# Attention output written in one run by VectorE, and put in token order by GpSimd

**Profile.** One profiled execution on the slowest core, in us unless ns is written; L12 is line 12 of the kernel. 1 busy time (PEld: TensorE's weight loads), 2 busy tenths in 40 slices (PEclk: granted clock), 3 DMA queues, 4 the chain that ended last, 5 costly groups with the idle time before them and its releaser, 6 DMA issues.

```text
span 1111.2 us, 20764 instructions; the slowest of 8 cores (1104.0 to 1111.2 us)
## 1 busy us (share of the span) xinstructions
PE 1032.3 (93%) x7560; PEld 596.3 (54%) x7560; DVE 650.2 (59%) x1119; ACT 564.2 (51%) x844; POOL 146.1 (13%) x167
## 2 busy tenths in 40 slices
PE   3898999889998858999999999999999999999995
PEld 1454567555655534655555555555555555555553
DVE  1363312468877746664565798888888887113324
ACT  3334454657665655536554476666666665012111
POOL 0000000000000000000000034444444435000000
PEclk9899999999999989999999999999999999999998
DMA  9585965723120939103000003222222224802324
GB/s 224 146 174 157 212 138 98 156 60 106 31 87 2 153 102 205 73 1 58 1 1 1 1 8 53 38 39 39 38 39 39 38 40 71 139 1 61 62 61 122
DMA packets 53603, 85.39 MB, mean 77 GB/s; under 512 B 28032, under 2 KB 41472, under 8 KB 51456
## 3 DMA queue, kind: packets, MB, share of 16 engines
q0 software_dynamic: 10320, 35.68, 19.7%
q1 hardware_dynamic: 43184, 48.39, 16.1%
HBM read 107.14 MB, written 12.58 MB: 108 GB/s over the span
## 4 chain that ended last, share of the span: by engine, by line
PE 81%; DVE 6%; DMA 5%; ACT 4%; issue 3%; DVEq 0%; ACTq 0%; POOL 0%; POOLq 0%; SPq 0%
PE psall L495 56%; PE psall L867 14%; PE psall L699 5%; PE psall L619 5%; DVE attnT L1268 3%; DMA w_in<-w_in 3%; DMA xs<-xb 1%; PE psall L593 1%; ACT rec L963 1%; DMA wdn<-w_down 1%; ACT rec L965 1%; PE psall L856 1%; DVE t L1225 1%; DVE p L1285 0%; ACT e_sb L980 0%
## 5 line engine op out<-in xcount | busy, mean ns | idle before, releaser
L495 PE MATMUL psall<-hf,wup 128*128 128x412 bf16 (+1 forms) x1760 | 308.3, 336 | 0.1
L495 PEld LDWEIGHTS psall<-hf,wup 128*128 128x128 bf16 x1760 | 170.4, 97 | 137.7 <-issue 0.4
L867 PE MATMUL psall<-act,wdn 128*128 128x410 bf16 (+1 forms) x880 | 158.9, 336 | 0.9 <-DMA wdn<-w_down 0.9
L1505 POOL TENSOR_TENSOR act<-tg,tv 128x410 bf16<-128x410 f32 (+1 forms) x110 | 116.3, 1058 | 313.0 <-ACT tg L1139 312.9
L867 PEld LDWEIGHTS psall<-act,wdn 128*128 128x128 bf16 x880 | 85.7, 97 | 68.8 <-issue 1.2
L1151 ACT ACTIVATE tv<-psall,vecs 128x410 f32<-128x410 f32 (+1 forms) x110 | 76.2, 692 | 64.4 <-PE psall L495 64.4
L1404 DVE SCALAR_TENSOR_TENSOR tv<-psall,vecs,tv 128x410 f32<-128x410 f32 (+1 forms) x110 | 70.7, 643 | 47.3 <-ACT tv L1151 47.3
L1151 ACT ACTIVATE tg<-psall,vecs 128x410 f32<-128x410 f32 (+1 forms) x110 | 76.1, 692 | 37.8 <-PE psall L495 37.8
L495 PE MATMUL psall<-hown,wb 128*128 128x410 bf16 (+1 forms) x480 | 91.8, 337 | 2.5 <-DVE convT L1233 1.6
L1425 DVE TENSOR_TENSOR xres<-psall,xres 128x410 f32<-128x410 f32 (+1 forms) x40 | 23.3, 583 | 118.3 <-PE psall L867 118.3
L1164 ACT ACTIVATE sqz<-xres 128x410 bf16<-128x410 f32 (+1 forms) x40 | 21.3, 543 | 132.4 <-DVE xres L1425 132.4
(11 more groups left out here) (132 smaller groups left out, 1370.7 us busy)
## 6 DMA issues: line engine op xcount, KB each, us to landing
wup<-w_up POOLq DMA_DIRECT2D x22, 512.0 KB, 6.1
xs<-xb SPq DMA_DIRECT2D x7, 1536.0 KB, 9.5
yT<-xres SPq DMA_DIRECT2D x16, 410.0 KB, 6.1
wdn<-w_down POOLq DMA_DIRECT2D x8, 704.0 KB, 15.1
xres<-xT SPq DMA_DIRECT2D x3, 1640.0 KB, 21.1
xs<-xb SPq DMA_DIRECT2D x4, 1024.0 KB, 7.1
vscr<-vst SPq DMA_DIRECT2D x32, 128.0 KB, 5.3
V<-vscr SPq DMA_DIRECT2D x8, 512.0 KB, 6.6
```

The lines of the kernel that those rows point to most:

```text
L495: m = t.matmul(out, lhsT=lhsT, rhs=rhs, start=i == 0, stop=i == len(pairs) - 1)
L867: x = t.matmul(bank(b, n), lhsT=wdn3[oc][:, q, :], rhs=act_of(j, q)[:, 0:n], start=q == 0, stop=q == NPAIR - 1)
L1505: g.tensor_tensor(out=act_of(j, q)[:, 0:n], in0=tg[i % 3][:, 0:n], in1=tv[i % 3][:, 0:n], op=ALU.mult).then_inc(s_ab, 1)
```

**Old kernel.**

| | before |
|---|---|
| time, median of 3 | 1115.73 us (1114.71 to 1290.55) |
| the profiled execution's own time | 1112.73 us |
| its span | 1111.2 us |
| TensorE (PE) busy | 1032.3 us, 93% |
| VectorE (DVE) busy | 650.2 us, 59% |
| ScalarE (ACT) busy | 564.2 us, 51% |
| GpSimd (POOL) busy | 146.1 us, 13% |
| chain that ended last, by engine | PE 81%, DVE 6%, DMA 5%, ACT 4%, issue 3% |
| share of `attnT` L1268 in that chain | 3% |

**Reference program.**

```python
DILATED_PATTERNS = ((128, 1), (512, 4), (2048, 16))
...
    branches = [dilated_window_attention(qh, kh, vh, rel_bias, w, d) for (w, d) in DILATED_PATTERNS]
    m_all = branches[0][1]
    for _, m_i, _ in branches[1:]:
        m_all = jnp.maximum(m_all, m_i)
    num = jnp.zeros_like(branches[0][0])
    den = jnp.zeros_like(m_all)
    for o_i, m_i, s_i in branches:
        wt = s_i * jnp.exp(m_i - m_all)
        num = num + wt * o_i
        den = den + wt
    attn = (num / den)[:, :, :s].transpose(0, 2, 1, 3).reshape(b, s, ATTN_WIDTH).astype(h.dtype)
    conv = gate_b * causal_dwconv(gate_c * x_in, w_short_conv)
    mixed = jnp.concatenate([rms_norm(attn, g_attn_out), rms_norm(conv, g_conv_out)], axis=-1)
    return mixed @ w_out
```

**Patch.** Fifteen of the sixteen groups (all but the last) are multiplied into a small contiguous buffer `atmp`, and GpSimd copies that to its strided places in `attnT`; the last group and the "x" columns are written as before. VectorE waits for the copy of the group before, since there is one buffer. Everything that reads `attnT` now also waits for the copies. GpSimd's weight loads of this stage are put between its copies, in the order of the rounds.

```diff
+    atmp = sb("atmp", 203264, 512, BF16)
...
+    s_pm = sem("attnplace_pool")
...
+    pm_no = {}
+    for R in range(N_RD - 1):
+        if R in grp_no and group_of[R][1] != "x":
+            pm_no[R] = len(pm_no) + 1
+    N_PM = len(pm_no)
+
+    def residue_rows(row, r):
+
+        return row.rearrange("p (i k r) -> p r k i", k=4, r=4)[:, r, :, :]
...
         act.wait_ge(s_at, N_GR - 5)
+        act.wait_ge(s_pm, pm_no[max(R for R in pm_no if group_of[R][0] == 2)])
...
         act.wait_ge(s_at, N_GR)
+        act.wait_ge(s_pm, N_PM)
...
             if r == "x":
                 out, in0, in1 = attnT3[:, hp, 0:2], num[:, 0:2], rec[gr % 2][:, 0:2]
+            elif R in pm_no:
+                if pm_no[R] > 1:
+                    dve.wait_ge(s_pm, pm_no[R] - 1)
+                out, in0, in1 = atmp, num, rec[gr % 2]
             else:
-                out = attnT3[:, hp, 2:NE].rearrange("p (i k r) -> p r k i", k=4, r=4)[:, r, :, :]
-                in0, in1 = v3(num, 4), v3(rec[gr % 2], 4)
+                out, in0, in1 = residue_rows(attnT3[:, hp, 2:NE], r), v3(num, 4), v3(rec[gr % 2], 4)
             v.tensor_tensor(out=out, in0=in0, in1=in1, op=ALU.mult).then_inc(s_at, 1)
...
-        for oc in (2, 3):
-            pool.wait_ge(s_bg, bcx_no["B", oc - 2, NCB - 1])
-            load_wb(oc)
-
-
-        pool.wait_ge(s_bg, bcx_no["B", 2, NCB - 1])
-        pool.wait_ge(s_p, hp_bt[2])
-        g.dma_start(out=w_out3, in_=w_out_d).then_inc(d_wout, 16)
-        pool.wait_ge(s_av, hp_av[2])
-        g.dma_start(out=w_xqT3, in_=w_xqT_d).then_inc(d_wxq, 16)
+        last_b = {oc: max(R for R in fill_of for it in fill_of[R] if it == ("B", oc, NCB - 1)) for oc in range(3)}
+        for R in range(N_RD - 1):
+            for oc in (2, 3):
+                if R == last_b[oc - 2] + 1:
+                    pool.wait_ge(s_bg, bcx_no["B", oc - 2, NCB - 1])
+                    load_wb(oc)
+            if R == max(R_ for R_ in av_no if group_of[R_][0] == 2):
+                pool.wait_ge(s_bg, bcx_no["B", 2, NCB - 1])
+                pool.wait_ge(s_p, hp_bt[2])
+                g.dma_start(out=w_out3, in_=w_out_d).then_inc(d_wout, 16)
+                pool.wait_ge(s_av, hp_av[2])
+                g.dma_start(out=w_xqT3, in_=w_xqT_d).then_inc(d_wxq, 16)
+            if R in pm_no:
+                hp, r, last = group_of[R]
+                pool.wait_ge(s_at, grp_no[R])
+                g.tensor_copy(out=residue_rows(attnT3[:, hp, 2:NE], r), in_=v3(atmp, 4)).then_inc(s_pm, 1)
```

More of the change, by code:

```diff
@@ L1253, in onorm @@
                 dve.wait_ge(s_at, N_GR)
+                dve.wait_ge(s_pm, N_PM)
             part = mix3[half][:, :, e0:e0 + n]
```

**Estimate beforehand.** TensorE was taken to bound the kernel, sharing the bound in attention with the chain handing back the numerator bank; 6.9 plus 4.8 us of waits, 11.7, less hand-over, gave about 10 us: 1105.5 us, a 0.9% gain, range 1098 to 1114.

**Effect.** Faster: a run takes 1.0% less time than it did.

| | before | after |
|---|---|---|
| time, median of 4 | 1115.47 us | 1103.85 us (1102.68 to 1104.42) |
| ratio to before, 95% interval | | 0.9897 (0.9877 to 0.9916) |
| span of the profiled execution | 1111.2 us | 1102.9 us |
| attention, first to last product of 128x512, median of the 8 cores | 183.8 us | 173.8 us |
| of it up to the first product of the last head pair | 150.3 us | 141.9 us |

A forecast was written before the change was run, and what follows sets the result against it.

The forecast's parts named there:

- the 24 us that the shorter products free: VectorE in attention: fifteen products each hand their bank back about 1.6 us earlier, some 24 us of VectorE time in all.
- nine short ones: TensorE's attention waits where projection matmuls fill the time before: estimated nine, about 6.9 us, early release giving no more.
- three long ones: TensorE's other attention waits, 7.7 us, where no filling is left: each gives the full 1.6 us, 4.8 us together.
- the hand-over: Part of each short TensorE wait in attention that stays, lowering the gain from 11.7 to about 10 us.
- the 10 us of the prediction: Gain expected in the attention stage: 11.7 us from TensorE's waits, about 10 us after the hand-over part stays.
- that the copies cost nothing: Attention stage: one added GpSimd copy per group, on an engine idle there, with no cost in the sum.
- a way to a slower kernel: Copies hold VectorE off SBUF, 66 us against 24 freed; all 42 on the path gives 1158 us; slower by over 2%: 0.04.
- estimated at 4.4 us: GpSimd's copy per group in attention: from its 1058 ns product of 410 columns, 512 columns and VectorE's strided-store stretch.
- The one buffer was free in time: Attention groups follow each other by 9.5 us, so the single buffer is free before the next group needs it.
- nothing is won or given back behind the stage: Behind attention TensorE runs nearly without a gap, so nothing more is won and nothing won is given back.

**Why the prediction was right, and where it was off.**

**The main cause.** The kernel became 1.03% faster (1115.47 to 1103.85 us) because VectorE's product in one run takes 691 ns instead of 2326, so that TensorE gets the group's PSUM banks back 1.6 us earlier: its waits for the product fell from 14.6 to 4.1 us. The proof is the kernel in which everything else of the change stayed but the bank was handed back only after GpSimd's copy: it took 1124.86 us, 1.05% more than the kernel before, with VectorE as little busy as in the change (642.7 and 642.1 us, 650.2 before). The time that VectorE saves does not make the gain by itself, though it counts. Of the 24 us that the shorter products free only 8 us are left, as operations held up by GpSimd's copies take the rest; where VectorE copied the groups itself, it was freed of 6 us (644.2 us), and the attention stage was as short as with the change (173.8 us both, 183.8 before). With no copy on either engine VectorE was busy for 628.3 us, and the part of the stage ahead of the last head pair was 4.0 us shorter than with VectorE's own copies. How much of the 10.0 us that the stage gained comes from the 8 us, no run separates.

**The waits were sized nearly rightly.** The prediction split TensorE's 14.6 us of waits into nine short ones with 6.9 us and three long ones with 7.7 us, and let the long ones, which it put where no projection is left to fill the time, give 1.6 us each. Core 0 of the kernel before shows the long ones: one at the end of the third head pair and two in the last pair (idle time and its releaser at the end of each line):

```profile
350.11 0.22 PE L619 MATMUL psall<-p,V 128*64 128x64 bf16 x2 [2.09 <-DVE attnT L1268]
```

```profile
382.40 0.22 PE L619 MATMUL psall<-p,V 128*64 128x64 bf16 x2 [2.08 <-DVE attnT L1268]
...
385.88 0.41 PE L619 MATMUL psall<-e_sb,V 128*64 128x128 bf16 x8 [0.83 <-DVE e_sb L1285]
...
390.58 1.47 DVE L1285 TENSOR_TENSOR e_sb<-e_sb,tab 128x1024 bf16<-128x1024 bf16 x2
391.19 0.22 PE L619 MATMUL psall<-p,V 128*64 128x64 bf16 x2 [3.59 <-DVE attnT L1268]
```

They add up to 7.76 us, which leaves 6.84 for the other nine. Ahead of the first two TensorE still had one projection (1.56 us) to fill the time, ahead of the third none. After the change TensorE's waits in the stage on core 0 read:

```profile
PE psall L631 <- DVE atmp L1287: 3.1, 3, 1.7
PE psall L631 <- DVE e_sb L1304: 3.1, 2, 2.3
...
PE psall L631 <- DVE attnT L1287: 1.0, 1, 1.0
```

The three waits with 3.1 us are what is left of the long ones (0.59, 0.88 and 1.68 us), so these gave 1.5, 1.2 and 1.9 us, together 4.61 us against 4.8 predicted. Eight of the nine short ones, 5.84 us, are gone altogether; the prediction let a part of each stand as the hand-over, and that part was no wait. The ninth stands as it was, since it is a wait for the small product of the two extra tokens, which the change leaves alone (core 0, before and after):

```profile
373.01 0.22 PE L619 MATMUL psall<-p,V 128*64 128x64 bf16 x2 [0.98 <-DVE attnT L1268]
```

```profile
367.16 0.22 PE L631 MATMUL psall<-p,V 128*64 128x64 bf16 x2 [0.98 <-DVE attnT L1287]
```

So the waits gave 10.5 us against the 10 us of the prediction, in which the deduction for the hand-over happened to stand in for this wait.

**The step that failed: that the copies cost nothing.** The prediction put the copies on an idle engine and priced them at nothing in its sum; that they hold VectorE off SBUF stood there only as a way to a slower kernel, all or nothing, at 1158 us, from 66 us of copies against 24 us freed. They do hold it, for a part of each copy: VectorE's busy time fell by 8 us instead of 24, so they stretched its operations by some 16 us in sum (an estimate from these two numbers), of which the stage pays a part. With the copies left out the kernel took 1097.95 us (ratio 0.9860), and the stage was 6.8 us shorter, about 5 us at like granted clock. The last head pair shows how, on core 0 after the change:

```profile
375.28 2.48 POOL L1510 COPY attnT<-atmp 128x512 bf16<-128x512 bf16 x1 [18.81 <-DVE atmp L1287]
375.40 0.22 PE L631 MATMUL psall<-p,V 128*64 128x64 bf16 x2 [0.88 <-DVE atmp L1287]
375.59 2.74 DVE L1240 SCALAR_TENSOR_TENSOR t<-ub,vecs,t 128x410 f32<-128x410 f32 x2
...
380.37 0.41 PE L631 MATMUL psall<-e_sb,V 128*64 128x128 bf16 x8 [2.31 <-DVE e_sb L1304]
...
384.21 2.43 POOL L1510 COPY attnT<-atmp 128x512 bf16<-128x512 bf16 x1 [6.45 <-DVE atmp L1287]
384.23 2.92 DVE L1304 TENSOR_TENSOR e_sb<-e_sb,tab 128x1024 bf16<-128x1024 bf16 x2 [0.15 <-ACT e_sb L992]
384.33 0.26 PE L631 MATMUL psall<-p,V 128*64 128x64 bf16 x2 [1.68 <-DVE atmp L1287]
```

The two waits for the bank shrink from 2.08 to 0.88 and from 3.59 to 1.68 us, 3.1 us together. But the copy stretches two convolution taps from 1.40 to 2.74 us; the weighting of the scores comes after them, and TensorE's wait for it grows from 0.83 to 2.31 us. That leaves 3.1 - 1.5 = 1.6 us, and on core 0 the pair did become 1.4 us shorter (33.24 to 31.83 us), at a granted clock of 0.79 instead of 0.85. Without the copies it took 28.9 us as the median of the cores, most of them at 0.88, and 30.6 us on a core at 0.78.

Which operations are held is told by their operands. The convolution taps and the weighting read two operands from SBUF: the taps went up to 1991 ns from 646, two weightings that began with a copy to 2.92 us from 1.47. On all eight cores every weighting and tap that began within 0.7 us of a copy's start was stretched. A product with one operand in PSUM, of 412 columns, ran in the middle of a copy in 0.59 us, as it does without one, and 32 such products of 410 columns that began 0.2 us after a copy did took 0.58 us. The Trainium skill, "SBUF — State Buffer", section "SBUF: two separate sides", says that VectorE and GpSimd have one pair of ports in common, that a VectorE operation with two SBUF inputs needs it against a GpSimd operation that reads SBUF, and that whoever comes first keeps it for the whole instruction. The traces agree on who is held, with these numbers. On how long they differ a little: a tap held from 328.75 us on was done 1979 ns later, at 330.73, before the copy's recorded end at 330.92, and two weightings that began at 291.93, when the copy of that group was recorded to 292.49, were not stretched (1.28 us). The recorded spans of GpSimd are rough, though.

**The copy was mis-sized, without effect on the sum.** It was estimated at 4.4 us, from VectorE's stretch for a strided store; it took 2.4 us. Whether GpSimd pays a smaller ratio for the stride, or starts from a shorter time for a copy in bf16 than for a product in f32, no run shows. The one buffer was free in time, as predicted: no wait of VectorE for the copy appears in the stage.

**The balance.** The stage lost 10.0 us, as much as the prediction's sum of about 10 us, out of 10.5 us less waiting for the products, against which stand at least 2.3 us lost to stretched operations (1.5 us in the last pair, 0.4 us at each of two groups in the third). What gave these back is only in part known: the transitions between the head pairs became 0.6 us shorter, and the rest stays open. The whole time fell by 11.5 us, and its interval, 9.4 to 13.7 us, holds the stage's figure. That nothing is won or given back behind the stage held: from the last product to the end the cores needed 692.9 us before and 693.0 us after (medians). The sum was closer than its reasoning, since the loss by the copies was not in it; that the total met the forecast is in part luck.

**What to carry to other kernels.**

Ask of a strided store not how long it keeps its engine busy but what waits for its end: here a PSUM bank, and splitting the store into a short one that frees the bank and a rearrangement that nobody waits for gave 1.0%. Price the rearrangement by the operations of the other engine that it will run beside: here a copy on GpSimd stretched those VectorE operations that take two operands from SBUF, and the cost came where such an operation stood between the copy and TensorE's next step. Where VectorE itself can rearrange from SBUF in about half the time of the strided product, as here, that is worth a trial beside the idle engine: in this kernel the stage came out equally long.

**What the hardware showed that was not expected.**

- The strided store of 128x512 bf16, 32 bytes apart, does not have one price: 2326 ns as a product of a PSUM and an SBUF operand in f32, 1259 ns as a copy of bf16 from SBUF on the same engine, 2421 ns as that copy on GpSimd. In one run the product takes 691 ns.
- In the last head pair the granted clock of TensorE is below full. On the slowest core after the change, three stretches of 5 us of this pair follow each other so (start and end, length, busy times of PE, PEld, DVE, ACT and POOL, granted clock, DMA share, GB/s):

```profile
375.00:380.00 5.00, 3.17 (x75) 2.39 (x73) 4.21 (x6) 2.77 (x4) 2.47 (x1) 1.00 1.06 202
380.00:385.00 5.00, 2.81 (x40) 2.21 (x40) 2.52 (x6) 2.52 (x5) 0.00 (x0) 0.65 0.04 6
385.00:390.00 5.00, 4.13 (x68) 3.49 (x70) 3.53 (x3) 3.04 (x3) 2.42 (x1) 0.50 0.01 3
```

TensorE idled for some 40% of two stretches, the clock fell from 1.00 to 0.65, and the third stretch ran at 0.50, the 1.2 GHz level, while TensorE was busy again. Over the pair core 0 was granted 0.85 before and 0.79 after; a shorter stage does not bring a better clock by itself, and this is a term that the prediction had no line for. Its price shows within one kernel, the one in which VectorE copies: two cores were granted 0.88 in this pair and needed 29.6 us, the other six 0.78 or 0.79 and needed 31.5 to 32.0 us.
